# Splitting each 2 MB expert weight transfer into two of 1 MB, with a TensorE wait for each half

## What was changed

`load` now issues two transfers for a tile. The first brings the first half of each partition's 16 KB and counts up `loaded`, as the whole tile did; the second brings the other 8 KB and counts up a new semaphore, `second_half` followed by the buffer's number. A tile of `w_gu` is thereby cut between its two pieces `k`, and a tile of `w_dn` between its second and third group of rows `c`.

On TensorE the wait on `loaded` stays. For `w_gu` tiles 0 to 2 a wait on `second_half` is put between the first eight matmul records and the last eight. For tile 3, whose matmuls run over `part` outside and `k` inside, both waits stand ahead of all 16. For `w_dn` tiles the new wait stands before `c == 2`, in the middle. What counts a buffer as free is as before.

```diff
@@ expert, gate and up
                 if j < 3:
-                    for k in (2 * j, 2 * j + 1):
-                        mm = gate_up(tile, side, (0, 1), k)
-                    mm.then_inc(ev("gu_used"), 1)
+                    gate_up(tile, side, (0, 1), 2 * j)
+                    pe.wait_ge(ev(f"second_half{slot}"), 16 * use + 16)
+                    gate_up(tile, side, (0, 1), 2 * j + 1).then_inc(ev("gu_used"), 1)
                 else:
+                    pe.wait_ge(ev(f"second_half{slot}"), 16 * use + 16)
                     for part in range(2):
                         for k in (6, 7):
                             mm = gate_up(tile, side, (part,), k)
@@ expert, down
                 for c in range(4):
                     k = 4 * j + c
+                    if c == 2:
+                        pe.wait_ge(ev(f"second_half{slot}"), 16 * use + 16)
                     for half in range(2):
@@ load, on SP
-            sp.dma_start(tile.rearrange("p (k n) -> p k n", k=k), src.rearrange("e p k n -> (e p) k n"))\
-                .then_inc(loaded, 16)
+            to, rows = tile.rearrange("p (k n) -> p k n", k=k), src.rearrange("e p k n -> (e p) k n")
+            sp.dma_start(to[:, 0:k // 2, :], rows[:, 0:k // 2, :]).then_inc(loaded, 16)
+            sp.dma_start(to[:, k // 2:k, :], rows[:, k // 2:k, :]).then_inc(ev(f"second_half{slot}"), 16)
```

## The computation

```python
def _moe(h, w_router, b_router, w_gu, b_gu, w_dn, b_dn):
    ...
    logits = (hf @ w_router + b_router).astype(jnp.float32)
    top_val, top_idx = lax.top_k(logits, TOP_K)          # TOP_K = 4 of N_EXPERTS = 32
    gates = jax.nn.softmax(top_val, axis=-1)
    ...
    def run_block(args):
        toks, e = args
        xb = h_pad[toks]
        gu = xb @ w_gu[e] + b_gu[e]                      # w_gu[e]: 1024 x 2048
        g, u = gu[:, :D_EXPERT], gu[:, D_EXPERT:]
        g = jnp.minimum(g, SWIGLU_LIMIT)
        u = jnp.clip(u, -SWIGLU_LIMIT, SWIGLU_LIMIT)
        act = (u + 1.0) * (g * jax.nn.sigmoid(SWIGLU_ALPHA * g))
        return act @ w_dn[e] + b_dn[e]                   # w_dn[e]: 1024 x 1024
```

## Where the time went without the edit

| | |
|---|---|
| timed, median of 3 runs | 1642.88 us (1639.77 to 1646.49) |
| the profiled execution's own time | 1639.43 us |
| its span, first to last instruction | 1637.6 us |
| TensorE matmul busy | 1545.6 us, 94% |
| VectorE / ScalarE busy | 28% / 17% |
| HBM read | 511.21 MB, 314 GB/s over the span |
| mean granted TensorE clock | 0.995 of full speed |

### Profiler output for the unedited kernel

The page is one execution under the profiler, slowest core; times in us unless marked ns, Lnnn a source line. Parts: engine busy times, 40 slices in busy tenths (PEclk is TensorE's granted clock), DMA queues, the critical chain, the costliest instruction groups (busy, mean ns, idle before and its releaser), DMA issues.

```text
span 1637.6 us, 18468 instructions
## 1 busy us (share of the span) xinstructions
PE 1545.6 (94%) x7521; PEld 876.1 (53%) x7521; DVE 450.9 (28%) x970; ACT 278.3 (17%) x552; POOL 21.5 (1%) x42
## 2 busy tenths in 40 slices
PE   7999899998999999999999999999999998998997
PEld 6768688786887778853333333333333333333232
DVE  2453463512445381231211211121112112111111
ACT  1234114223222431030000000000000000000000
POOL 4000000000000000000000000000000000000000
PEclk9999999999999999999999999999999999999999
DMA  9762895247322424679999999999999999999996
GB/s 262 187 204 103 289 328 178 85 148 246 136 103 78 154 103 154 257 308 422 428 427 427 428 427 427 429 428 428 427 427 429 428 427 427 427 427 428 427 425 289
DMA packets 83785, 515.19 MB, mean 315 GB/s; under 512 B 5412, under 2 KB 8772, under 8 KB 59152
## 3 DMA queue, kind: packets, MB, share of 16 engines
q1 hardware_dynamic: 81456, 511.35, 76.7%
q0 software_dynamic: 2240, 3.02, 1.9%
q10 hardware_dynamic: 32, 0.01, 0.0%
HBM read 511.21 MB, written 3.15 MB: 314 GB/s over the span
## 4 chain that ended last, share of the span: by engine, by line
PE 78%; DMA 14%; DVE 5%; ACT 2%; issue 2%; SPq 0%; ACTq 0%; DVEq 0%
PE psum L486 27%; PE psum L1156 20%; PE psum L1253 11%; DMA ring<-in_w_gu 9%; DMA w_down<-in_w_gu 4%; PE psum L1137 4%; PE psum L495 3%; PE psum L1146 2%; PE psum L1104 2%; PE psum L526 1%; PE psum L552 1%; PE psum L1241 1%; DVE hidden L2223 1%; DMA ring<-in_w_ada 1%; ACT ls L1420 1%
## 5 line engine op out<-in xcount | busy, mean ns | idle before, releaser
L486 PE MATMUL psum<-spare,ring 128*128 128x256 f32 x1504 | 332.8, 381 | 4.6 <-ACT spare L1463 4.4
L486 PEld LDWEIGHTS psum<-spare,ring 128*128 128x128 f32 x1504 | 283.2, 190 | 52.6 <-issue 11.6
L1156 PE MATMUL psum<-ring,hg 128*64 128x512 f32 x1040 | 233.3, 596 | 7.4 <-DMA ring<-in_w_gu 7.3
L1156 PEld LDWEIGHTS psum<-ring,hg 128*64 128x64 f32 x1040 | 71.0, 137 | 156.3 <-issue 140.0
L1156 PE MATMUL psum<-w_down,hg 128*64 128x512 f32 x656 | 146.3, 596 | 4.8 <-DMA w_down<-in_w_gu 4.8
L2214 DVE TENSOR_SCALAR gu<-psum 128x512 f32<-128x512 f32 x32 | 22.1, 692 | 326.2 <-PE psum L1156 326.2
L2226 DVE TENSOR_TENSOR o_slot<-psum,gain_rows 128x512 f32<-128x512 f32 x32 | 22.1, 692 | 319.1 <-PE psum L1253 319.1
L1156 PEld LDWEIGHTS psum<-w_down,hg 128*64 128x64 f32 x656 | 44.8, 137 | 97.8 <-issue 88.6
L1253 PE MATMUL psum<-w_down,hiddenT 128*64 128x512 f32 x352 | 78.0, 595 | 9.5 <-ACT hiddenT L1696 7.2
L1253 PE MATMUL psum<-ring,hiddenT 128*64 128x512 f32 x352 | 78.0, 594 | 8.3 <-issue 8.3
L1690 ACT ACTIVATE putT<-psum 128x256 f32<-128x256 f32 x32 | 12.3, 384 | 380.9 <-PE psum L1163 380.8
(11 more groups left out here) (417 smaller groups left out, 1461.3 us busy)
## 6 DMA issues: line engine op xcount, KB each, us to landing
ring<-in_w_gu SPq DMA_DIRECT2D x65, 2048.0 KB, 28.0
w_down<-in_w_gu SPq DMA_DIRECT2D x41, 2048.0 KB, 28.2
ring<-in_w_in SPq DMA_DIRECT2D x24, 2048.0 KB, 9.1
w_down<-in_w_dn SPq DMA_DIRECT2D x22, 2048.0 KB, 28.6
ring<-in_w_dn SPq DMA_DIRECT2D x22, 2048.0 KB, 31.5
ring<-in_w_ada SPq DMA_DIRECT2D x12, 2048.0 KB, 9.2
spare<-in_w_gu SPq DMA_DIRECT2D x11, 2048.0 KB, 28.1
nine<-in_w_gu SPq DMA_DIRECT2D x11, 2048.0 KB, 29.6
```

The source lines that it names most:

```text
L486: mm = pe.matmul(bank[0:m, c * T:(c + 1) * T], w[:, k, c0 + c * P:c0 + c * P + m], src[:, k, :], start=(i == 0), stop=(i == k_n - 1))
L1156: mm = pe.matmul(psum[half * CAP:(half + 1) * CAP, loop_bank(4 + part), :], hg[:, k, side, :], w[:, c0:c0 + 512], start=False, stop=(k == ...
```

## Timing with the edit

New time over old: 1.0108, so slower.

| | before | after |
|---|---|---|
| median | 1641.87 us (4 runs, 1639.77 to 1646.49) | 1660.93 us (4 runs, 1657.92 to 1662.33) |
| ratio after / before | | 1.0108 (95% interval 1.0087 to 1.0129) |
| span of the profiled execution | 1637.6 us | 1659.0 us |
| mean granted TensorE clock | 0.995 | 0.988 |

The changed kernel is slower by 1.08%, that is 17.7 us (14.3 to 21.2). The forecast was 1657 us, +14 us.

What follows compares the result with a forecast made beforehand. The prediction took the DMA weight stream as the bound from 724 us: 181 tiles, each slowed by added packets, gave 14 us, with waits and issues at 0. On the 1642.88 us median that made 1657 us, range 1642 to 1669.

Steps and rivals of the forecast that it cites:

- The stream bounds the phase: Expert phase from 724 us: the end is the weight stream's end plus a fixed tail, 181 tiles at 4.912 us.
- The packets: Weight stream: eight more packets a tile on each engine at 9.1 ns, 72.5 ns a tile, 13.1 to 14.8 us in all.
- The new waits cost 0: TensorE: six added waits an expert taken as 0, bounded above by 0.73 us each.
- The second issue on SP costs 0: SP: one more issue adds 0.4 us to each 4.9 us of stream; SP is ahead by 28 us, so 0.
- Free packets: Weight stream, limit of the cheaper-packet rival: at no packet price the time is 1643 us; cheaper packets had chance 0.22.
- packets at twice the price: Weight stream, dearer rival: 8 KB pieces read worse from HBM, 1670 us; dearer cases together had chance 0.12.
- the early start: Before 724 us, faster rival: buffers freed sooner bring the stream forward by 9 us, to 1634 us; chance 0.04.
- a fixed part for each transfer paid in turn: Weight stream: each added transfer pays about 2.0 us, 362 us in all, or 380 us from the row; chance 0.01.
- the wait is split: TensorE begins a tile at half landed, up to half of 3.65 us sooner; costed at 0, the tail included.
- the 56 us: Sign: TensorE's two experts early in the phase still take 56.2 us.
- the 23 us from the last `w_gu` tile to the end: Sign at the tail: from the start of the last `w_gu` tile to the end still 23 us.
- The first DMA in the chain near 1145: Sign: TensorE's lead of about 28 us is used up, so a DMA enters the chain near 1145 us, not 1283.

Runs made afterwards that it cites:

- one transfer of 8 KB pieces: Against the kernel before: each tile still one transfer and one wait, but each partition's 16 KB comes from two places in HBM; 1659.01 us, ratio 1.0088.
- the waits alone: Against the kernel before: one 2 MB transfer a tile, with added mid-tile waits on the semaphore already waited for; 1642.97 us, ratio 0.9994.
- the transfers alone: Against the changed kernel: still two 1 MB transfers a tile, but TensorE waits for both ahead of every tile; 1659.44 us, ratio 1.009.
- even and odd partitions: Two 1 MB transfers a tile, one for even and one for odd partitions, 16 KB pieces whole, both waited for at tile start; 1644.15 us, 1.0008 of before.
- tile 3 by halves: Against the changed kernel: tile 3's matmuls also go half by half, with the second half's wait between them; 1656.34 us, 1.0079 of the kernel before.
- four transfers: Each tile in four 512 KB transfers, 4 KB a partition in each, TensorE waiting for all four at tile start; 1696.41 us, 1.033 of the kernel before.

## Looking back

### Why the prediction was right, point by point

The steps that held. *The stream bounds the phase*, and what is added to a tile's time there is added to the end: 83 ns x 181 = 15.1 us of the 17.7. *The packets* are the price: forecast 72.5 ns a tile and 0 to 9 for the small packet, measured 78 (one transfer of 8 KB pieces) and 5 more with the second transfer. Choosing the upper end of 0 to 9.1 ns was right; the 2 KB rows foretold 8 KB and 4 KB. The prediction's doubt whether the price is the packet's or that of pieces apart in HBM is not settled, as every packet here is such a piece; the sum is the same for both. *The new waits cost 0*: 0.9994 for the waits alone. *The second issue on SP costs 0*: the sum is right, though the reason given is not: SP is not idle beside the stream but held up by the queue, and what covers its 0.4 us is that the queue is full.

The rivals fall. Free packets would have left slices of 427, packets at twice the price about 413, and the early start brought nothing forward (the transfers alone). The Trainium skill, "DMA: Bandwidth & Descriptors", section "Why small descriptors are slow", with its 3 cycles a packet (3.5 ns by its clock), is not borne out: 8.1 to 9.8 ns were measured from 4 to 8 KB. Nor is a fixed part for each transfer paid in turn: even and odd partitions show 7 ns, where the Trainium skill, "DMA: Bandwidth & Descriptors", section "Anatomy of one DMA", has 2.0 us (for transfers that GpSimd issues, while SP issues these); in a full queue this part lies beside other bytes.

The step that was mis-sized is "the wait is split", and in it "at the tail nothing is gained either ... I cost this part at 0". It costs 1.7 us. Tiles 0 to 2 begin with their first half and end 1.83 us after their second; tile 3 needs both. Its wait is then the tile's 4.99 us less 1.83 = 3.15 us in one piece, where before the change 1.25 us stood ahead of each tile. Behind the long stand the clock is at the lower level and the 16 matmuls take 1.7 us more. The transfers alone (23.0 us tail) and tile 3 by halves (no stand over 0.6 us, clock 1.00) show that it is this. With it the sum is 15.1 + 1.7 = 16.8 us, inside the measured 14.3 to 21.2. The 15.1 alone would lie there too, so the 1.7 us rest on the traces.

Of the signs that the prediction names, the packets, the 420 GB/s and the 56 us held; the 23 us from the last `w_gu` tile to the end became 24.65. "The first DMA in the chain near 1145" could not be read there, because the chain goes over SP's held-up issues from 1058 us; TensorE's own waits show it, first ahead of 1154.00. That this is so close is in part luck, for the 1283 us of before was misread. In the earlier trace rows a DMA's row starts with its issue; TensorE's first wait ends 35.21 us later:

```profile
1318.87 3.65 PE L1156 MATMUL psum<-ring,hg 128*64 128x512 f32 x16 [1.25 <-DMA ring<-in_w_gu]
```

Counted to there, the same working gives a lead of about 29.6 us, which at 3.7 us a pair ends near 1174 us. The time forecast does not use this.

### What to carry to other kernels

Where a stream of large transfers has its engines full, look at the size of a partition's piece, not of the transfer: halving a 16 KB piece cost 1.7% of the stream, and earlier starts behind a full stream gave nothing back. If a consumer should begin early, split only the transfers on whose landing the end waits (here 1.3 us for the last tile, seen in the trace alone), and split the consumer's waits evenly, so that its idle time does not gather in one long stand. A chain that goes over an issuing engine need not mean that this engine binds: compare the stream's rate in a stretch where issues are free.

### What the runs showed of the hardware

- One price of about 8 to 10 ns for a packet and engine describes full streams with pieces of 4, 8 and 16 KB: 407, 420 and 427 GB/s; 32 KB reach 429. No run tells the packet's price from that of reading one more piece of HBM.
- SP's issue is held up by the number of packets in the queue, not by that of transfers. In the changed kernel a transfer lands 26.5 us after its issue, about 5.3 tiles or 1,360 data packets; in the kernel with four transfers 14.2 us, 2.75 tiles or 1,410; with one transfer of 8 KB pieces 32.3 us, 6.5 tiles or 1,660, of which an issue itself takes 4.4 to 4.8 us. A single depth of the queue does not come out of these. With 128 data packets a tile, nine buffers hold 1,152 at most; single issues took 0.33 us before, and up to 1.64 with even and odd partitions.
- A tile lands with its slowest engine: with four transfers tiles landed 5.20 us apart where the mean of the engines gives 5.157, and at the end an engine's share (0.07) ran on for 8 us.
- Transfers to 64 neighbouring partitions ran at half the rate (216 GB/s), with all 16 engines busy, and those to every second partition at 427. The Trainium skill, "DMA: Bandwidth & Descriptors", section "Rules for kernel authors", advises against transfers to disjoint partition halves because they serialize; here the cost depends on which halves: a factor of two, or 7 ns a tile.
- TensorE's clock was at its lower level after the changed kernel's stands of 3.05 to 3.15 us and stayed at the upper one with stands of 0.55 to 1.3 us between tiles. In between the runs draw no line: behind 2.16 us (changed kernel, tile at 1574.19) 16 matmuls took 3.65 us, behind 2.08 us (four transfers, tile at 1297.49) 5.35.
